# Attention's second product with the exponentials stationary and V moving, its sums put into token order through DRAM

## The chip, the cores and the metric

One Trainium2 chip, all 8 NeuronCores, each with the same program on two of the 16 sequences. The metric is the device time in microseconds of the slowest core. Engines are called PE (TensorE), DVE (VectorE), ACT (ScalarE), POOL (GpSimd) and SP (SyncE, which issues DMAs).

## The reference

A decoder layer in two sub-layers; the change lies in the attention branch of the first. Cut to that:

```python
DILATION_GROUPS = ((128, 1), (512, 4), (2048, 16))   # (window, dilation), 4 heads of 64 each
# per group: q, k, v gathered by residue class t mod dilation, in blocks of 128 queries,
# each block sees its own and the preceding block of keys of its class
scores = q @ k.T / sqrt(64) + alibi, masked
p = exp(scores - max); denom = sum(p)
out = (p @ v) / denom;  lse = max + log(denom)
# over the three groups, for each of 4 head slots:
mix_w = softmax(stack(lses)); att = sum(mix_w * stack(outs))      # (B, S, 256)
branch_a = att @ w_branch_att
```

The kernel leaves out the subtraction of the maximum, so that the mixture of the groups is the sum over the groups of p @ v divided by the sum over the groups of the denominators. S is 2048 and the width 1024; the rest of the layer (pooling branch, gates, output projection, LayerNorms, SwiGLU) is not touched.

## The kernel before, in words

Everything is kept transposed, channels on partitions and tokens along the free dimension (`hT`, `attT`). A sequence runs through `seq_body`: q/k and v of the first group, then `att_all`, then two halves of 1024 tokens each (`half_body`: gates, output projection, LayerNorm, FFN).

`att_all` is an order written out by hand: 26 steps t over six phases (group g, head pair hp), four steps each. In step t it issues first the second product (`out`) of the two pairs of blocks of step t - 2, then the scores of the two pairs of step t, and then, one by one, the exponentials of these scores and the fill units of this step: q/k of the next phase (`qk_units`), v of the next group (`v_units`), in sequence 0 also the modulation (`mod_unit`, L422, 2-column matmuls) and the folding of pooling weights, in the last six steps the projection and the bands of the pooling branch (L746). `scores` (L601) uses 64 rows of the array for each of two heads e_; DVE adds the bias (L615), ACT takes the exponential (L620) into ring buffers in T3 and T4.

`out` (L631) is the second product. For a block of queries and each of its one or two blocks of keys it issues four matmuls with 64 stationary and 128 moving columns, head e_ into partitions 64 e_ and up of one PSUM bank:

```python
for den in range(2):
    for i, (kb, kp, rel) in enumerate(keys):
        for e_ in range(2):
            lh = ones_t[:] if den else aT3.A(kb * 256 + (2 * hp + e_) * 64, [[1, 64]])
            acc(e_, den * 256 + j * 128, lh, pt_ap(NPT * e_ + kp % NPT, rel, [[1, 128]]), ...)
```

So the sums of the exponentials come out 64 times over, one copy for each channel. With 31, 28 and 16 pairs of query and key blocks in the three groups, two head pairs and two sequences there are 300 such sets of four. The results lie channel by token: group 0 is copied to T1 (L514 on ACT, L519 on DVE), groups 1 and 2 are added there with strides of 4 and 16 tokens (L660 on DVE). `norm_units` turns the sums into reciprocals by Ln and Exp on ACT (L670, L671) and multiplies on DVE (L674) into `attT`.

Weights come through a ring of NW = 6 slots, loaded by POOL (L188) as slots come free, in the order of use; SP issues all other DMAs in program order.

## Time and profile before

| | |
|---|---|
| median of 3 runs | 1979.45 us (1978.94 to 1979.69) |
| profiled execution, span of the slowest core (core 2) | 1978.6 us, 0.85 us less than the median of the timed runs |
| spans of the 8 cores | 1974.2 to 1978.6 us |
| busy PE / PEld / DVE / ACT / POOL | 1890.4 (96%) / 990.6 (50%) / 889.0 (45%) / 806.2 (41%) / 140.5 us (7%) |
| of it L631, the second product | 38.5 us with V, 38.4 us with ones |
| chain that ended last | PE 88%, DVE 4%, ACT 3%, issue 3%, DMA 2% |
| DMA | 193.48 MB, 98 GB/s over the span |

The page has one execution, taken on the slowest core; a time of its own besides the span is not given, so the span is set against the median of the timed runs. Matmuls are pipelined: the length of one (219 ns for 128 columns) is from its start to its modelled end, and what one costs in a stream is the distance from start to start. Two matmuls in different parts of the array may run at the same time.

### The profile page before, as it was taken

The numbers are of one execution on the slowest core, as the hardware profiler recorded it, in microseconds if no ns is written. First come the engines' busy times: TensorE is split into PE (matmuls) and PEld (weight loads), VectorE is DVE, ScalarE is ACT, GpSimd is POOL, SyncE is SP. The second block draws the span as 40 slices with busy tenths as digits, with TensorE's granted clock in tenths as the row PEclk, the third lists the DMA queues.
The fourth block names the chain that finished last, engine by engine and source line by source line (L and its number), as shares of the span: only waits on it lengthen the run. The fifth ranks groups of instructions, "written<-read, shape, count | busy, mean of one in ns | idle before, by whom it ended". The sixth has DMA issues, their size and how long they took to land.

```text
span 1978.6 us, 33160 instructions; the slowest of 8 cores (1974.2 to 1978.6 us)
## 1 busy us (share of the span) xinstructions
PE 1890.4 (96%) x11644; PEld 990.6 (50%) x11824; DVE 889.0 (45%) x1446; ACT 806.2 (41%) x1395; POOL 140.5 (7%) x268
## 2 busy tenths in 40 slices
PE   1999999999999999999999999999999999999996
PEld 0666754444446544444455676444444564444444
DVE  0446553552324635524266656355231464552326
ACT  0565442651027427410277644256101642651046
POOL 1101000000000000100000000000000000001000
PEclk9999999999999999999999999999999999999998
DMA  9977553444444575557452124443444457449302
GB/s 193 232 119 127 99 139 65 75 74 73 79 79 90 116 155 118 86 117 156 79 113 60 24 52 114 90 68 64 84 79 71 80 130 164 76 69 155 64 1 86
DMA packets 60113, 193.48 MB, mean 98 GB/s; under 512 B 6960, under 2 KB 9008, under 8 KB 58672
## 3 DMA queue, kind: packets, MB, share of 16 engines
q0 software_dynamic: 38016, 136.20, 40.7%
q1 hardware_dynamic: 21936, 55.14, 8.9%
q8 instruction: 99, 1.62, 0.3%
q14 instruction: 62, 0.51, 0.1%
HBM read 300.24 MB, written 18.87 MB: 161 GB/s over the span
## 4 chain that ended last, share of the span: by engine, by line
PE 88%; DVE 4%; ACT 3%; issue 3%; DMA 2%; DVEq 0%; POOL 0%; ACTq 0%; SPq 0%; POOLq 0%
PE ps L379 65%; PE ps L1113 15%; PE ps L631 2%; DMA T<-xT 1%; PE ps L1144 1%; PE ps L887 1%; DVE T L920 1%; PE ps L601 1%; DVE T L926 1%; DMA wring<-w_ada 1%; PE ps L1140 1%; PE ps L746 1%; PE ps L834 1%; DVE T L1047 1%; DVE T L615 0%
## 5 line engine op out<-in xcount | busy, mean ns | idle before, releaser
L379 PE MATMUL ps<-T,wring 128*128 128x512 bf16 x3134 | 704.0, 379 | 3.9 <-issue 0.6
L379 PEld LDWEIGHTS ps<-T,wring 128*128 128x128 bf16 x3200 | 312.8, 98 | 378.2 <-issue 1.6
L379 PE MATMUL ps<-hT,wring 128*128 128x512 bf16 x1730 | 398.7, 381 | 22.0 <-ACT hT L475 13.8
L1098 ACT ACTIVATE sg_t<-ps 128x512 f32<-128x512 f32 x176 | 103.6, 596 | 528.4 <-PE ps L379 522.7
L1113 PE MATMUL ps<-T,wring 128*128 128x512 bf16 (+1 forms) x1446 | 310.9, 371 | 4.2 <-DVE T L1099 2.8
L1099 DVE TENSOR_TENSOR T<-ps,sg_t 128x512 bf16<-128x512 f32 x176 | 121.0, 691 | 411.1 <-PE ps L379 365.8
L1047 DVE SCALAR_TENSOR_TENSOR T<-ps,GA,T 128x512 f32<-128x512 f32 (+1 forms) x264 | 193.9, 734 | 207.0 <-PE ps L1113 145.5
L379 PEld LDWEIGHTS ps<-hT,wring 128*128 128x128 bf16 x1792 | 172.1, 98 | 220.9 <-issue 24.0
L1113 PEld LDWEIGHTS ps<-T,wring 128*128 128x128 bf16 x1472 | 143.5, 98 | 166.6 <-issue 8.9
L379 PE MATMUL ps<-wring,hT 128*128 128x256 bf16 x1792 | 206.1, 276 | 0.9 <-ACT T L620 0.4
L379 PEld LDWEIGHTS ps<-wring,hT 128*128 128x128 bf16 x1792 | 182.7, 108 | 23.9 <-issue 2.5
L620 ACT ACTIVATE T<-T 128x256 bf16<-128x256 f32 (+1 forms) x232 | 107.5, 478 | 83.8 <-DVE T L615 79.7
L615 DVE TENSOR_TENSOR T<-ps,bias_t 128x256 f32<-128x256 f32 (+1 forms) x232 | 103.1, 499 | 4.6 <-PE ps L601 0.3
L1011 DVE TENSOR_TENSOR t_t<-ps,sg_t 128x512 f32<-128x512 f32 x64 | 44.3, 692 | 132.0 <-PE ps L379 126.1
L1007 ACT ACTIVATE sg_t<-ps 128x512 f32<-128x512 f32 x64 | 37.9, 593 | 143.2 <-PE ps L379 143.2
L660 DVE TENSOR_TENSOR T<-ps,T 128x512 f32<-128x512 f32 x64 | 68.2, 1072 | 59.7 <-PE ps L631 56.7
L926 DVE TENSOR_TENSOR T<-T,st_t 128x512 f32<-128x512 f32 (+1 forms) x136 | 88.0, 656 | 14.1 <-ACT st_t L914 6.6
L920 DVE TENSOR_TENSOR T<-T,st_t 128x512 f32<-128x512 f32 (+1 forms) x136 | 88.4, 654 | 2.4 <-ACT ybs_t L823 1.3
L960 ACT ACTIVATE T<-T,prm 128x512 f32<-128x512 f32 (+1 forms) x72 | 54.3, 764 | 70.9 <-DVE T L926 69.9
L1023 DVE TENSOR_TENSOR t_t<-ps,sg_t 128x512 f32<-128x512 f32 x64 | 44.2, 691 | 60.8 <-PE ps L379 60.8
L1140 PE MATMUL ps<-T,wring 128*128 128x512 bf16 x280 | 63.8, 379 | 0.4
L932 ACT ACTIVATE T<-T,B,G 128x512 bf16<-128x512 f32 x64 | 50.6, 808 | 33.5 <-DVE T L926 33.5
(106 smaller groups left out, 1325.8 us busy)
## 6 DMA issues: line engine op xcount, KB each, us to landing
wring<-w_gate POOLq DMA_DIRECT2D x40, 512.0 KB, 6.8
wring<-w_up POOLq DMA_DIRECT2D x40, 512.0 KB, 7.3
T<-xT SPq DMA_DIRECT2D x32, 512.0 KB, 11.9
wring<-w_down POOLq DMA_DIRECT2D x32, 512.0 KB, 7.3
T<-xT SPq DMA_DIRECT2D x14, 1024.0 KB, 12.2
outT<-T SPq DMA_DIRECT2D x56, 256.0 KB, 3.9
wring<-w_ada POOLq DMA_DIRECT2D x24, 512.0 KB, 12.6
wring<-w_pi POOLq DMA_DIRECT2D x16, 512.0 KB, 6.3
```

Source lines behind the costliest of these rows:

```text
L379: fns = [lambda lhsT=lhsT, rhs=rhs, i=i: nc.tensor.matmul(psum[bank][:, cols[0]:cols[1]], lhsT, rhs, start=(i == 0), stop=(i == n - 1)) fo ...
L615: k.op(DVE, lambda tmp=tmp, src=src, bsrc=bsrc: nc.vector.tensor_tensor(tmp, src, bsrc, ALU.add), reads=[ps_reg[sbk[e_]], r_const], writes ...
L620: k.op(ACT, lambda pt=pt, tmp=tmp: nc.scalar.activation(pt, tmp, AF.Exp), reads=treg, writes=preg)
L660: k.op(DVE, lambda: nc.vector.tensor_tensor(dst, src, dst, ALU.add), reads=[ps_reg[ob]] + aregs, writes=aregs)
L920: k.op(DVE, lambda: nc.vector.tensor_tensor(yap, yap, st_t[:, 2 + 2 * si, 0:w], ALU.subtract), reads=yreg + [r_st[2 + 2 * si]], writes=yreg)
L926: k.op(DVE, lambda: nc.vector.tensor_tensor(yap, yap, st_t[:, 1 + 2 * si, 0:w], ALU.mult), reads=yreg + [r_st[1 + 2 * si]], writes=yreg)
L960: k.op(ACT, lambda: nc.scalar.activation(yap, yap, AF.Identity, bias=prm[:, 3, m:m + 1], scale=prm[:, 2, m:m + 1]), reads=yreg + [r_const] ...
L1047: k.op(DVE, lambda: nc.vector.scalar_tensor_tensor(ydst, psum[bk][:, 0:w], GA[:, gsel, m, b:b + 1], ydst, ALU.mult, ALU.add), reads=[ps_re ...
L1098: k.op(ACT, lambda: nc.scalar.activation(sg_t[:, si, :], psum[bg][:, :], AF.Silu), reads=[ps_reg[bg]], writes=[r_sg[si]])
L1099: k.op(DVE, lambda: nc.vector.tensor_tensor(actT_ap(fl, tt * 512, 512), psum[bu][:, :], sg_t[:, si, :], ALU.mult), reads=[ps_reg[bu], r_sg ...
L1113: k.group([lambda kf=kf: nc.tensor.matmul(psum[bk][:, 0:w], wv(sd, kf, mi * 128, 128), actT_ap(kf, c0, w), start=(kf == 0), stop=(kf == nf ...
L1140: k.group([lambda bk=bk, sl=sl, fo=fo: nc.tensor.matmul(psum[bk][:, :], wv(sl, kk, fo, 128), h2ap(kk, tt), start=(kk == 0), stop=False)], ...
```

## The change

It turns the second product around. The exponentials of a key block (128 keys by 128 queries) are the stationary operand, and V of one head with a column of ones behind it, 65 columns, moves. The result lies token by channel, query on partition, 65 columns for each head and block, 260 for a pair of blocks. V's tile in T3 grows to 16 x 320 (`VB`, four heads of 66 columns), the ones are written by `v_ones` once in a sequence; the exponential buffers go from 8 to 6 for each head (`NPT`).

The three groups have different tokens on a partition, so the sums in T1 change their order between groups: `done` stores each quarter of a head pair to a scratch tensor in DRAM (`attd`) and, behind the fourth, reads the whole back in the order of the next group, all on SP. The groups now run in the order 0, 2, 1 (dilations 1, 16, 4; `GO`), and group 1 takes its blocks so that a step completes 512 tokens in a row (`blk`). In the last group `done` takes the reciprocal of the sums (8 columns) and multiplies on DVE into a bf16 tile, and `turn`, put among the fill units of the same step, brings four blocks of it back to channel by token by matmuls against an identity kept behind the pooling bands, and ACT copies them to `attT`. `norm_units` goes.

The diff, cut:

```diff
+GO = (0, 2, 1)
+VB = 320
+VH = 66
+RS = 2080
-NPT = 8
+NPT = 6
...
-                    copy_evac(eng or k.evac_eng(), aT3.A(gb * 256, [[1, 512]]), psum[bk][:, :], None, [ps_reg[bk]], aT3.R(gb * 256, 512))
+                    copy_evac(eng or k.evac_eng(), aT3.A(gb * VB, [[VB, 2], [VH, 4], [1, 64]]), ps_ap(bk, 0, [[256, 2], [64, 4], [1, 64]]),
+                              None, [ps_reg[bk]], aT3.R(gb * VB, 2 * VB))
...
+        def v_ones():
+            k.op(DVE, lambda: nc.vector.memset(aT3.A(64, [[VB, 16], [VH, 4], [1, 1]]), 1.0), writes=aT3.R(0, 16 * VB))
...
-                    fns.append(lambda: nc.tensor.matmul(psum[ob][64 * e_:64 * e_ + 64, col:col + 128], lh, rh, start=first, stop=final))
+                    fns.append(lambda: nc.tensor.matmul(psum[ob][:, col:col + 65], lh, rh, start=first, stop=final))
...
-                    for den in range(2):
-                        for i, (kb, kp, rel) in enumerate(keys):
-                            for e_ in range(2):
-                                lh = ones_t[:] if den else aT3.A(kb * 256 + (2 * hp + e_) * 64, [[1, 64]])
-                                acc(e_, den * 256 + j * 128, lh, pt_ap(NPT * e_ + kp % NPT, rel, [[1, 128]]), i == 0, i == len(keys) - 1)
+                    for e_ in range(2):
+                        for i, (kb, ks, rel) in enumerate(keys):
+                            acc((2 * j + e_) * 65, pt_ap(e_, ks, rel, [[1, 128]]),
+                                aT3.A(kb * VB + (2 * hp + e_) * VH, [[1, 65]]), i == 0, i == len(keys) - 1)
...
-                k.op(DVE, lambda: nc.vector.tensor_tensor(dst, src, dst, ALU.add), reads=[ps_reg[ob]] + aregs, writes=aregs)
-            return scores, out
+                    k.op(DVE, lambda: nc.vector.tensor_tensor(dst, psum[ob][:, 0:260], dst, ALU.add), reads=[ps_reg[ob]] + aregs, writes=aregs)
+
+            def done(so):
+                o = R0 + so * 520
+                regs = aT1.R(o, 520)
+                st = ph // 2
+                if st < 2:
+                    scr = attd[st][b][hp]
+                    if g == 0:
+                        dst = AP(scr.tensor, scr.offset + so * 512 * 130, [[130, P], [128 * 130, 4], [1, 130]])
+                        src = aT1.A(o, [[130, 4], [1, 130]])
+                    else:
+                        dst = AP(scr.tensor, scr.offset + so * 520, [[RS, P], [1, 520]])
+                        src = aT1.A(o, [[1, 520]])
+                    k.dma(SP, tl_aw[4 * hp + so], [(dst, src)], reads=regs, writes=[r_attd[st][b][hp][so]])
+                    if so == 3:
...
+                        k.dma(SP, tl_ar[hp], [(dst, src)], reads=r_attd[st][b][hp], writes=aT1.R(R0, RS))
+                    return []
+                bi = so % 2
+                k.op(DVE, lambda: nc.vector.reciprocal(rc_t[:, bi, :], aT1.A(o + 64, [[65, 8]])), reads=regs, writes=[r_rc[bi]])
+                k.op(DVE, lambda: nc.vector.tensor_tensor(
+                    atk_ap(bi, 0, [[64, 8], [1, 64]]), aT1.A(o, [[65, 8], [1, 64]]),
+                    rc_t[:, bi, :].unsqueeze(2).broadcast_to([P, 8, 64]), ALU.mult), reads=regs + [r_rc[bi]], writes=atk_regs(bi))
+
+                def turn():
+                    bk = new_bank()
+                    k.group([lambda r=r: nc.tensor.matmul(psum[bk][:, r * 128:(r + 1) * 128], atk_ap(bi, r * 128, [[1, 128]]),
+                                                          bands_t[:, 4 * BW:4 * BW + 128], start=True, stop=True) for r in range(4)],
+                            reads=atk_regs(bi) + [r_bands], writes=[ps_reg[bk]])
+                    copy_evac(ACT, attT[:, hp, so * 512:(so + 1) * 512].rearrange("p (t r) -> p t r", r=4), ps_ap(bk, 0, [[1, 128], [128, 4]]),
+                              None, [ps_reg[bk]], [r_attT[hp][so]])
+                return [turn]
...
                     for pr in (2 * so, 2 * so + 1):
                         parts[po][1](pr)
+                    for f in parts[po][2](so):
+                        fill.insert(min(3, len(fill)), f)
```

How the order of work moves is seen in three places. First PE in step 3 of sequence 0, from the fill units of the step before into the second product (ps is a PSUM bank; T3 holds V and one head's exponentials, T4 the other's). Before, up to the end of the first of four query blocks:

```order
L379 MATMUL ps5<-hT,wring 128x512 x8
L422 MATMUL ps6<-scT_t,wring 128x2 x16
L631 MATMUL ps7<-T3 64x128
L631 MATMUL ps7<-T4,T3 64x128
L631 MATMUL ps7<-T3 64x128
L631 MATMUL ps7<-T4,T3 64x128
L631 MATMUL ps7<-T3,ones_t 64x128
L631 MATMUL ps7<-T4,ones_t 64x128
L631 MATMUL ps7<-T3,ones_t 64x128
L631 MATMUL ps7<-T4,ones_t 64x128
```

With the change, the same place up to the scores (L658 is `out`, L630 the scores, L399 and L441 the lines of the fill units):

```order
L399 MATMUL ps5<-hT,wring 128x512 x8
L441 MATMUL ps6<-scT_t,wring 128x2 x16
L658 MATMUL ps7<-T3 128x65 x2
L658 MATMUL ps7<-T3,T4 128x65 x2
L658 MATMUL ps7<-T3 128x65 x2
L658 MATMUL ps7<-T3,T4 128x65 x2
L658 MATMUL ps0<-T3 128x65 x2
L658 MATMUL ps0<-T3,T4 128x65 x2
L658 MATMUL ps0<-T3 128x65 x2
L658 MATMUL ps0<-T3,T4 128x65 x2
L630 MATMUL ps1<-T2 128x256
```

The eight matmuls of one query block with two key blocks become four, two for each head; the whole stage has 16 where it had 32, at the same place between fill units and scores.

PE, a step of the last group in sequence 0, with a turn (L711) among fill units:

```order
L658 MATMUL ps<-T 128x65 x8
L630 MATMUL ps<-T 128x256 x8
L399 MATMUL ps<-wring,ybs_t 128x256 x4
L399 MATMUL ps<-hT,wring 128x512 x8
L399 MATMUL ps<-wring,ybs_t 128x256 x4
L711 MATMUL ps<-bands_t,T 128x128 x4
L399 MATMUL ps<-wring,ybs_t 128x256 x4
L399 MATMUL ps<-hT,wring 128x512 x8
```

The turn waits for DVE (additions, reciprocal, multiplication) behind the second product of its step; three fill units stand between.

SP in sequence 0, from the load of the pooling weights on, with the change:

```order
L194 DMA sg_t<-w_pgT 128x2048
L194 DMA attd<-T 128x4x130
L194 DMA T<-attd 128x2080
L194 DMA attd<-T 128x4x130 x4
L194 DMA T<-attd 128x2080
L194 DMA attd<-T 128x520
L194 DMA wfold<-u_t 128x2048
L194 DMA attd<-T 128x520
L194 DMA wfold<-u_t 128x2048
L194 DMA attd<-T 128x520 x2
L194 DMA T<-attd 128x4x520
```

Before, only the load of the pooling weights and the stores of folded weights (wfold) stood here; now stores and read-backs of the sums (attd) stand between them, and a read-back waits for the four stores of its head pair.

## Rows read from the trace of the kernel before

**Rows 1.** Windows of attention, sequence 0: us, busy PE, PEld, DVE, ACT, POOL, clock, DMA.

```profile
87.00:114.00 27.00, 26.29 (x344) 15.53 (x346) 14.62 (x29) 18.20 (x36) 3.18 (x6) 1.00 1.01 167
114.00:141.00 27.00, 26.66 (x320) 19.54 (x323) 13.98 (x37) 16.98 (x35) 2.65 (x5) 1.00 0.65 107
```

**Rows 2.** Cores: span and mean granted PE clock.

```profile
core 0: 1974.5 us, clock 0.996
...
core 2: 1978.6 us, clock 0.994
```

**Rows 3.** Groups of PE by shape: count, busy us, mean ns, idle before.

```profile
L379 PE MATMUL ps<-wring,hT 128*128 128x256 bf16 x1792 | 206.1, 276 | 0.9 <-ACT T L620 0.4 <-ACT u_t L514 0.3
...
L631 PE MATMUL ps<-T 128*64 128x128 bf16 x600 | 38.5, 223 | 0.1
...
L422 PE MATMUL ps<-scT_t,wring 128*128 128x2 bf16 x384 | 13.2, 164 | 29.8 <-DMA wring<-w_ada 29.8
...
L746 PEld LDWEIGHTS ps<-bands_t,u_t 128*128 128x128 bf16 x480 | 21.4, 96 | 3.9 <-issue 3.4
```

**Rows 4.** Timeline of PE, one stage of the second product: start, length in us, instructions.

```profile
220.76 5.73 PE L379 MATMUL ps<-wring,hT 128*128 128x256 bf16 x51
...
226.50 0.22 PE L631 MATMUL ps<-T,ones_t 128*64 128x128 bf16 x2
...
226.84 0.22 PE L631 MATMUL ps<-T,ones_t 128*64 128x128 bf16 x2
226.99 0.40 PE L601 MATMUL ps<-T 64*128 64x128 bf16 x8
```

**Rows 5.** Timeline of PE, one unit of 2-column matmuls.

```profile
181.61 0.54 PE L422 MATMUL ps<-scT_t,wring 128*128 128x2 bf16 x16
```

**Rows 6.** Timeline of PE, the pooling bands of one channel group.

```profile
249.72 1.41 PE L746 MATMUL ps<-bands_t,u_t 128*128 128x128 bf16 x30
```

**Rows 7.** Timeline of PE, scores right behind full-array matmuls.

```profile
77.84 0.49 PE L379 MATMUL ps<-wring,hT 128*128 128x256 bf16 x3
78.26 0.61 PE L601 MATMUL ps<-T 64*128 64x256 bf16 x8
```

**Rows 8.** Groups of DVE by line and shape.

```profile
L660 DVE TENSOR_TENSOR T<-ps,T 128x512 f32<-128x512 f32 x64 | 68.2, 1072 | 59.7 <-PE ps L631 56.7
...
L615 DVE TENSOR_TENSOR T<-ps,bias_t 128x256 f32<-128x256 f32 x104 | 39.4, 421 | 0.2 <-issue 0.2
...
L674 DVE TENSOR_TENSOR attT<-T 128x512 bf16<-128x512 f32 x16 | 10.8, 685 | 0.3 <-issue 0.3
...
L428 DVE TENSOR_TENSOR modT<-ps,badaT_t 128x4 f32<-128x4 f32 x24 | 3.8, 158 | 30.8 <-PE ps L422 30.7
```

**Rows 9.** Waits of PE: us in total, times, longest.

```profile
PE ps L746 <- DVE T L660: 2.3, 4, 0.8
...
PE ps L601 <- DVE T L521: 1.2, 2, 0.6
```

**Rows 10.** Timeline of DVE, last copy of head pair 0, first addition of the next group.

```profile
106.31 0.69 DVE L519 COPY T<-ps 128x512 f32<-128x512 f32 x1 [2.81 <-PE ps L601]
...
148.09 2.07 DVE L660 TENSOR_TENSOR T<-ps,T 128x512 f32<-128x512 f32 x2 [7.38 <-PE ps L631]
```

**Rows 11.** DMA queues of the page, and issues: count, KB each, median us to landing.

```profile
q1 hardware_dynamic: 21936, 55.14, 8.9%
...
T<-xT SPq DMA_DIRECT2D x14, 1024.0 KB, 12.2
outT<-T SPq DMA_DIRECT2D x56, 256.0 KB, 3.9
```

**Rows 12.** Weight ring: first and last of 15 loads issued in turn by POOL; landing.

```profile
75.38 0.54 POOL L188 DMA_DIRECT2D wring<-w_ada  x1 [6.92 <-PE ps L379]
...
148.06 0.53 POOL L188 DMA_DIRECT2D wring<-w_ada  x1 [9.06 <-PE ps L631]
...
DMA to landing us min/median/max: 3.8/8.2/18.8
```

More of the change, by code:

```diff
@@ L224, in build_program @@
     wfold = nc.dram_tensor("wfold", [4, P, KC, 256], BF16, kind="Internal").ap()
+    attd = [[[nc.dram_tensor(f"attd{st}{b}{hp}", [S * 130], F32, kind="Internal").ap() for hp in range(2)]
+             for b in range(NB)] for st in range(2)]
     with contextlib.ExitStack() as es:
@@ L289, in build_program, with atk_ap, atk_regs @@
         sgp = sg_t[:].ap[0][0]
+        T1b = T1[:].bitcast(BF16)
+        T1b_pitch = T1b.ap[0][0]
+        r_rc = [Reg(), Reg()]
+        r_attd = [[[[Reg() for _ in range(4)] for hp in range(2)] for b in range(NB)] for st in range(2)]
+        def atk_ap(i, off, dims):
+            return AP(T1b.tensor, T1b.offset + 2 * 5120 + i * 512 + off, [[T1b_pitch, P]] + [list(d) for d in dims])
+        def atk_regs(i):
+            return aT1.R(5120 + i * 256, 256)
         def t4b(off, dims):
@@ L329, in build_program @@
         tl_pg = Tl(k.sem("dpg"))
+        tl_aw = [Tl(k.sem(f"daw{i}")) for i in range(8)]
+        tl_ar = [Tl(k.sem(f"dar{i}")) for i in range(2)]
         tl_h = [Tl(k.sem(f"dh{i}")) for i in range(8)]
@@ L404, in emit_consts0 @@
             k.op(DVE, lambda: nc.vector.memset(onesm[:], 1.0 / D), writes=[r_ones])
-            k.op(DVE, lambda: nc.vector.memset(ones_t[:], 1.0), writes=[r_ones])
             k.op(DVE, lambda: nc.vector.memset(eps_t[:], LN_EPS / (ALPHA * ALPHA)), writes=[r_ones])
@@ L589, in att_parts, with blk, slot @@
             qkr = aT2.R(qo, 4096)
+            R0 = hp * RS
+            def blk(pr, j):
+                return (2 * (pr % 2) + j) * 4 + pr // 2 if g == 1 else 2 * pr + j
+            def slot(pr):
+                return (8 * ph + pr) % NPT
             def scores(pr):
-                gb2 = 2 * pr
-                ws = [256 if ((gb2 + j) % nb) < nb - 1 else 128 for j in range(2)]
+                ws = [256 if (blk(pr, j) % nb) < nb - 1 else 128 for j in range(2)]
                 sbk = [new_bank(), new_bank()]
@@ L618, in soft @@
                         tmp = aT4.A(ti * 512 + j0 * 256, [[256, nj], [1, w]])
-                        pt = pt_ap(sidx, j0 * 256, [[256, nj], [1, w]])
+                        pt = pt_ap(e_, slot(pr), j0 * 256, [[256, nj], [1, w]])
                         k.op(ACT, lambda pt=pt, tmp=tmp: nc.scalar.activation(pt, tmp, AF.Exp), reads=treg, writes=preg)
@@ L646, in out @@
[L646 removed]
+                o = R0 + pr * 260
+                dst, aregs = aT1.A(o, [[1, 260]]), aT1.R(o, 260)
                 if g == 0:
[L648 to L659 removed]
@@ L660, in out @@
-                k.op(DVE, lambda: nc.vector.tensor_tensor(dst, src, dst, ALU.add), reads=[ps_reg[ob]] + aregs, writes=aregs)
-            return scores, out
-        def norm_units(hp):
-            out = []
-            for q in range(4):
-                no, do = hp * 4096 + q * 512, hp * 4096 + 2048 + q * 512
-                def f(do=do):
-                    dv, ar = aT1.A(do, [[1, 512]]), aT1.R(do, 512)
-                    k.op(ACT, lambda: nc.scalar.activation(dv, dv, AF.Ln), reads=ar, writes=ar)
-                    k.op(ACT, lambda: nc.scalar.activation(dv, dv, AF.Exp, scale=-1.0), reads=ar, writes=ar)
-                def f2(no=no, do=do, q=q):
-                    k.op(DVE, lambda: nc.vector.tensor_tensor(attT[:, hp, q * 512:(q + 1) * 512], aT1.A(no, [[1, 512]]), aT1.A(do, [[1, 512]]), ALU.mult),
-                         reads=aT1.R(no, 512) + aT1.R(do, 512), writes=[r_attT[hp][q]])
-                out.append((f, f2))
-            return out
@@ L682, in att_all @@
+            return scores, out, done
+        def att_all(b, fills):
+            parts = [att_parts(b, ph) for ph in range(6)]
+            vnext = {ph: v_units(GO[ph // 2 + 1], ACT) for ph in (1, 3)}
             for t in range(26):
@@ L1274, in seq_body @@
         def seq_body(b, bg):
+            v_ones()
             if b == 0:
@@ L1322, in seq_body @@
             bd = [p1_band_units(g, 0, DVE if g > 1 else None) for g in range(4)]
-            nu = norm_units(0)
             last = spread(pj[0] + pj[1] + bd[0] + pj[2] + bd[1] + pj[3], 6)
-            for i in range(4):
-                last[2 + i].append(nu[i][0])
-                if i < 3:
-                    last[3 + i].append(nu[i][1])
             if b > 0:
@@ L1332, in seq_body @@
                     fills[i] = [f for j, f_ in enumerate(fills[i]) for f in [f_] + late[j]]
-            att_all(fills + last)
+            att_all(b, fills + last)
             if b == 0:
                 emit_derived2()
-            n1 = norm_units(1)
-            tail = bd[2] + bd[3]
-            run(tail, [n1[0][0], nu[3][1], n1[1][0], n1[0][1], n1[1][1]], 1)
-            bg = [n1[2][0], n1[3][0], n1[2][1], n1[3][1]]
-            bg = half_body(b, 0, bg)
+            run(bd[2] + bd[3])
+            bg = half_body(b, 0, [])
             return half_body(b, 1, bg)
```

92 lines of the change are left out of this document (43 added, 49 removed).

## The prediction

> **What bounds the kernel now.** I read the page's busy shares first, where TensorE (PE) is busy nearly throughout and VectorE (DVE) and ScalarE (ACT) less than half, then attention stretch by stretch, the cores' spans, and last single stages of PE. In the first two phases of attention of sequence 0 PE works 26.29 and 26.66 of 27 us, DVE about 14, ACT about 17 to 18 [rows 1]; some matmul records are missing, so PE is nearer to full than that. So attention too is bound by PE's instruction stream: what leaves that stream leaves the time, and what leaves DVE or ACT is worth only the waits that it causes. The spans differ by clock: core 0 ran 1974.5 us at 0.996 of full clock, core 2, the profiled one, 1978.6 at 0.994 [rows 2]. The sum is made against core 2's span; the median of the timed runs, 1979.45, is 0.85 us above it, and I carry that over unchanged.
>
> **The change, part by part.**
>
> *Matmuls of the second product.* Before, each pair of a head's block and a key block takes four 128-column matmuls of two heads, two with V and two with ones as the 64-column stationary operand: 600 with V [rows 3] and, by the same loop, as many with ones. Two heads run at once in two halves of the array: from the second to the last start of one stage six pairs take 226.84 - 226.50 = 0.34 us, so a pair costs 57 ns [rows 4]. 600 pairs x 56.7 ns = 34.0 us.
>
> After, each becomes one full-array matmul per head with 65 moving columns, whose last column is the sum: 600 of them, each with a new 128x128 stationary operand. No row has 65 columns. From below, a 2-column matmul with a load of its own for each takes (0.54 - 0.164) / 15 = 25 ns, 0.164 being the profile's length of a single one [rows 3, 5]; from above, the 57 ns of a 128-column pair. In between, 256 columns, again each with its own load, take (5.73 - 0.276) / 50 = 109 ns [rows 3, 4], that is 106.7 at 2.4 GHz plus 2.4. I take 65 / 2.4 + 2.4 = 29.5 ns. That the load stays hidden behind so short a stream is seen in the pooling stage: by its code 16 matmuls of 128 columns and 14 of 16 columns, a load for each, take 1.41 us [rows 6]; 16 x 55.7 leaves (1.41 - 0.17 - 0.89) / 14 = 25 ns for the short ones, no more than the 2-column ones, so load and stream overlap and the longer one counts. 600 x 29.5 = 17.7 us (15.0 at 25 ns, 34 at 57).
>
> A recommendation speaks against this: the Trainium skill, TensorEngine Tiling (Array Packing), "When to Use Tiling", advises, where the moving side would have 64 columns or fewer, to swap the operands and tile the columns twofold, which is the shape that the kernel leaves; by it the turn would gain nothing. For the V part alone the rows agree: two heads cost 57 ns as a tiled pair and 59 turned, 0.7 us more over 300. The gain is in the ones products, 300 pairs x 57 = 17 us, that a 65th column replaces.
>
> *Change of tiling.* The last 256-column matmul ahead of a tiled stage starts at 220.76 + 5.73 - 0.276 = 226.21, its successor could start at 226.32 and starts at 226.42: 0.1 us lost. From the last pair (226.84 + 0.057) to the scores at 226.99 another 0.09 [rows 4]. From the full array straight to the scores it is the same once: 77.84 + 0.49 - 0.276 + 0.109 = 78.16 against 78.26 [rows 7]. Turned, the stage is full-array like the work ahead of it, so one of its two changes goes: 24 stages x 2 sequences, and once more in the last two steps of each, which have no scores: 52 x 0.094 = 4.9 us.
>
> *Turning back.* Two sequences x 2 head pairs x 4 quarters x 4 matmuls of 128 columns = 64 x 55.7 ns = 3.6 us added, full-array between full-array work.
>
> *DVE and ACT.* The 64 additions of 128x512 with strided writes take 1072 ns; the new ones have 260 contiguous columns, next to the 421 ns of a 128x256 addition, so 0.43 us. The 16 multiplications (685 ns) stay, each with a reciprocal of 8 columns ahead of it (0.16 us, by the 158 ns of a tiny DVE operation) [rows 8]. The 16 pairs of Ln and Exp leave ACT, 16 copies come. All of it is behind PE; if that cover went, DVE would still have less to do than before. Two waits of PE move. Four waits on the slow additions, 2.3 us, should go, since each pair of additions gets 1.3 us shorter. But the scores of a new phase wait for the evacuation of its last q/k unit, which a long stage of the second product covered; two such waits cost 1.2 us now [rows 9]. The stage shrinks from 32 slots to 16 (0.47 us), in the phases with one key block to 8 (0.24), so some six more waits of 0.5 us may come: + 3 us. Net + 0.7. The ones for V's 65th column, two small DVE memsets, and V's strided evacuation cost nothing that PE sees.
>
> *Through DRAM.* Eight times 512 x 130 x 4 numbers (1.06 MB) are stored and read back. A store waits on DVE or ACT, a read-back on its four stores, and behind it on SP stand the next head pair's stores, the load of the pooling weights, the stores of the folded weights and later x: all have several us. The earliest user is DVE's addition of the next group; came the data late, DVE's bias additions would queue behind it, and behind these the exponentials and PE. In sequence 0 the last copy of head pair 0 starts at 106.31, the first addition of the next group at 148.09 [rows 10]: 41 us. A 256 KB store lands in 3.9 us, a 1 MB load in 12.2 [rows 11]: with the waits between them some 17 us, and 25 if the load takes 19, as the slowest ring load does [rows 12], so the wait is hidden. The bytes compete with weights: SP's queue moved 55.14 MB in 8.9% of the 16 engines' span, 176 us, so 313 GB/s [rows 11]. From 87 to 141 us the engines are taken 1.01 and 0.65 [rows 1]: 9.5 us free, 4.3 MB new, 13.6 us of work. The 4 us of lag are covered: 15 ring loads are issued from 75.38 to 148.06, one per 5.2 us, some four ahead of use, 21 us, and land in 8.2 us [rows 12].
>
> **The sum.** -34.0 + 17.7 - 4.9 + 3.6 + 0.7 = -17 us; 1979.45 - 17 = **1962.5 us**.
>
> **Rivals.**
>
> *Load and stream add up.* If a 128x128 load cannot hide behind 65 columns, a slot is 25 + 27 = 52 ns, 31.2 us: the sum becomes -3.4, **1976.0 us**. Against it stands the pooling stage, where 16-column matmuls with loads take 25 and not 32 ns [rows 6]. The Trainium skill, TensorE: Matmul & The Clock Gate, "Back-to-back issue gap", gives 81 ns for a load and a matmul of 128 columns in a stream, which would mean such an addition. This trace does not agree: it has 109 ns for 256 columns with a load each [rows 4]. 9%.
>
> *The load itself is the bound: slower.* A full-array load is 96 ns long in the profile [rows 3]. If two could not follow each other faster, 600 x 96 = 58 us, and the time is 1979.45 + 58 - 34 - 4.9 + 3.6 + 0.7 = **2003 us**. The place is the 48 stages; it decides from a slot of 58 ns on, where 600 slots eat the 34.0 + 4.9 - 4.3 us that go. For it speaks only that length, against it the 25 ns at which 2-column matmuls with such loads follow each other [rows 5]. 5%.
>
> *The engines are too full.* One mean packet of SP's queue takes 176 us x 16 / 21936 = 128 ns of an engine [rows 11]. A group-0 store has 520-byte rows, 4096 in a sequence; at 128 ns each they want 33 us instead of 7, and the first 54 us of attention would lag by 30, of which the ring covers 13; at 64 ns nothing is lost. At the middle PE of sequence 0 waits some 9 us for weights: **1971.5 us**. 12%.
>
> *DVE holds PE.* The turn waits for two additions, reciprocal and multiplication: 0.86 + 0.85 = 1.7 us, covered by two or three units of PE work. If DVE comes as late as it does now for the pooling stage, 0.6 us each [rows 9], 16 turns cost 9 us: **1972 us**. 8%.
>
> **How the numbers follow.** The forecast has 66%: most of its terms are counted, and the one estimated price has two rows against its dear end. A measurement of this kernel tells about 0.2%, 4 us, from no change. The forecast, the full engines and the late DVE lie below that: faster 0.86. The added loads end at its edge: same 0.09. The bound by loads: slower 0.05. The range goes down to 1956: slots of 25 ns (2.7 us) and core 2's lost clock coming back, up to 4 us by the distance to core 0. Up it takes in the full engines and DVE to **1975**; only the two cases of loads lie outside.
>
> **What would show it.** A slot of 29 to 30 ns in the new stage; no gap ahead of it and 0.09 behind; additions of 0.43 us; no waits for read-backs, which land within 25 us; few DVE waits ahead of the turns. Slots near 52 or 96 make the forecast wrong, as do waits on weights between 87 and 200 us, or a granted clock that falls in more stretches than now.

## The result, and the profile after

The changed kernel takes **1989.58 us** (median of 5 runs) against 1979.45 of the kernel before: the ratio is 1.005, with a 95% interval of 1.0037 to 1.0063. It is slower by 10 us; 17 us less were forecast. Below, times are medians of undisturbed runs (executions in which one die ran at a visibly lower clock are left out); the expectations, written before, sometimes carry a median over all runs, up to 2 us higher. Ratios are always to the kernel before, run on the same chip. The experiments ran on five chips, on which the kernel before took 1978.9 to 1980.7 us; where two runs of different chips are set side by side, a difference of one or two us can be the chips', and the ratios are the better measure.

The spans and clocks of the cores, to set beside [rows 2], and SP's queue on the page, beside [rows 11]:

```profile
core 0: 1987.2 us, clock 0.990
...
core 2: 1975.5 us, clock 0.992
```

```profile
q1 hardware_dynamic: 35376, 72.19, 11.8%
```

In the profiled execution cores 0 and 2 are the slowest and the fastest, 12 us apart (4.4 before). SP's queue moves 17 MB more in 13440 packets more.

The terms on PE came as forecast. The groups of the changed kernel that answer to [rows 3, 8] (columns as there):

```profile
L679 DVE TENSOR_TENSOR T<-ps,T 128x260 f32<-128x260 f32 x64 | 27.3, 427 | 81.7 <-PE ps L658 70.4 <-PE ps L630 7.8
L658 PE MATMUL ps<-T 128*128 128x65 bf16 x600 | 26.6, 193 | 0.7 <-DVE T L643 0.4
...
L711 PE MATMUL ps<-bands_t,T 128*128 128x128 bf16 x64 | 6.2, 219 | 5.8 <-DVE T L801 3.4 <-DVE T L705 2.4
```

The additions take 0.43 us, where they took 1.07. One stage on PE's timeline, to set beside [rows 4]:

```profile
114.39 1.91 PE L399 MATMUL ps<-wring,hT 128*128 128x256 bf16 x16
116.14 0.65 PE L658 MATMUL ps<-T 128*128 128x65 bf16 x16
116.72 0.56 PE L630 MATMUL ps<-T 64*128 64x256 bf16 x8
```

Sixteen matmuls in (0.65 - 0.193) / 15 = 30 ns each (29.5 forecast). The last full-array matmul starts at 114.39 + 1.91 - 0.278 = 116.02, the stage 0.12 us later, about one slot of 256 columns: there is no gap ahead of it, and one of 0.1 us behind.

The loss lies in attention of sequence 0. Core 0 in windows that answer to [rows 1] (PE busy, PEld, DVE, ACT, POOL, clock, DMA):

```profile
87.00:114.00 27.00, 26.95 (x288) 14.91 (x287) 14.62 (x32) 18.95 (x40) 3.16 (x6) 1.00 1.03 158
114.00:141.00 27.00, 14.06 (x166) 10.44 (x165) 6.77 (x21) 6.88 (x16) 1.58 (x3) 0.84 0.86 150
141.00:168.00 27.00, 27.00 (x235) 19.03 (x232) 7.29 (x23) 14.62 (x33) 2.11 (x4) 0.90 0.99 164
```

PE stands for 12.9 us, and then runs at half clock (1.2 GHz) for a while. Of the lost clock in these windows, 27 x (0.16 + 0.10) = 7.0 us, the larger part falls while PE stands, where it costs nothing: the granted clock is 0.50 from 134 to 146 us, and PE starts again at 140.7. Eight matmuls of 512 columns ahead of the stop and behind it:

```profile
125.89 1.89 PE L399 MATMUL ps<-hT,wring 128*128 128x512 bf16 x8
...
141.13 3.57 PE L399 MATMUL ps<-hT,wring 128*128 128x512 bf16 x8
```

What the stop costs in all is read against the run without the way through DRAM (below), on the same core: the scores that start at 123.42 us here are 2.1 us behind those there, the next scores, at 149.43, 17.8 us. That is 15.6 us, 12.9 of standing and 2.7 of half clock. What PE waits for, from the waits of PE and of DVE in sequence 0:

```profile
PE ps L441 <- DVE T L538: 12.9, 1, 12.9
PE ps L630 <- ACT u_t L533: 2.6, 2, 1.5
PE ps L711 <- DVE T L801: 1.7, 1, 1.7
PE ps L711 <- DVE T L705: 1.2, 1, 1.2
```

```profile
DVE ybs_t L826 <- DMA sg_t<-w_pgT: 15.9, 1, 15.9
```

DVE waits for the pooling weights, and what stands behind them on DVE keeps PE. SP's timeline says why they are late, before and then after:

```profile
68.39 0.33 SPq L188 DMA_DIRECT2D sg_t<-w_pgT  x1
```

```profile
90.54 10.60 SPq L194 DMA_DIRECT2D attd<-T  x3
101.24 6.68 SPq L194 DMA_DIRECT2D sg_t<-w_pgT  x1
108.07 1.42 SPq L194 DMA_DIRECT2D attd<-T  x1
139.61 0.33 SPq L194 DMA_DIRECT2D T<-attd  x1
140.09 2.12 SPq L194 DMA_DIRECT2D attd<-T  x3
```

The load is issued at 101.24 and not, as before, at 68.39, since three stores of sums that wait for PE's steps stand ahead of it; its issue takes 6.68 us and it lands 35.3 us after it (12.1 before), at 136.6. The read-back follows at 139.61.

In sequence 1 nothing of this happens. From its first scores to the first product with `attT`, core 0's timeline has 172.9 us before and 170.2 after: 2.7 us gained, where the terms on PE say 8.8. So there were three theories: **A**, the order on SP makes transfers late; **B**, the stores of sums fill the 16 DMA engines whatever the order; **C**, PE loses to new waits, the turns' among them, at the end of attention.

### The profile page after: what moved, and what is told of

It is laid out like the page before. It is cut to its first block, busy times and chain, and to the rows that moved or that the text cites. A ratio compares the mean times of both kernels' runs of the same rounds, so it can differ in the third digit from the quotient of the medians.

```text
span 1987.2 us, 32314 instructions; the slowest of 8 cores (1975.5 to 1987.2 us)
## 1 busy us (share of the span) xinstructions
PE 1890.6 (95%) x11288; PEld 983.2 (49%) x11288; DVE 843.9 (42%) x1431; ACT 781.0 (39%) x1343; POOL 139.8 (7%) x268
## 4 chain that ended last, share of the span: by engine, by line
PE 88%; DMA 5%; ACT 2%; DVE 2%; issue 2%; DVEq 0%; POOL 0%; ACTq 0%; SPq 0%; POOLq 0%
PE ps L399 65%; PE ps L1155 15%; PE ps L1182 2%; DMA sg_t<-w_pgT 2%; DMA T<-xT 1%; PE ps L1186 1%; PE ps L929 1%; PE ps L876 1%; DMA wring<-w_ada 1%; PE ps L630 1%; DMA wfold<-u_t 1%; PE ps L788 1%; PE ps L658 1%; DVE T L962 0%; DVE T L643 0%
## 5 line engine op out<-in xcount | busy, mean ns | idle before, releaser
L399 PE MATMUL ps<-T,wring 128*128 128x512 bf16 x3200 | 708.9, 379 | 0.0
L399 PEld LDWEIGHTS ps<-T,wring 128*128 128x128 bf16 x3200 | 312.7, 98 | 378.5 <-issue 2.2
L399 PE MATMUL ps<-hT,wring 128*128 128x512 bf16 x1792 | 410.9, 382 | 14.9 <-ACT hT L494 14.1
L399 PEld LDWEIGHTS ps<-hT,wring 128*128 128x128 bf16 x1792 | 172.5, 98 | 221.5 <-issue 24.5
L399 PE MATMUL ps<-wring,hT 128*128 128x256 bf16 x1792 | 209.9, 278 | 1.4 <-ACT attT L533 1.4
L399 PEld LDWEIGHTS ps<-wring,hT 128*128 128x128 bf16 x1792 | 183.7, 108 | 26.0 <-issue 4.2
L648 ACT ACTIVATE T<-T 128x512 bf16<-128x512 f32 (+1 forms) x200 | 101.1, 522 | 72.1 <-DVE T L643 71.0
L643 DVE TENSOR_TENSOR T<-ps,bias_t 128x512 f32<-128x512 f32 (+1 forms) x200 | 97.6, 547 | 1.5 <-PE ps L630 0.3
L533 ACT CAST T<-ps 128x512 bf16<-128x512 f32 x80 | 46.6, 583 | 46.7 <-PE ps L399 43.6
## 6 DMA issues: line engine op xcount, KB each, us to landing
T<-xT SPq DMA_DIRECT2D x14, 1024.0 KB, 10.2
```

What stands on the lines that cost most here:

```text
L399: fns = [lambda lhsT=lhsT, rhs=rhs, i=i: nc.tensor.matmul(psum[bank][:, cols[0]:cols[1]], lhsT, rhs, start=(i == 0), stop=(i == n - 1)) fo ...
L643: k.op(DVE, lambda tmp=tmp, src=src, bsrc=bsrc: nc.vector.tensor_tensor(tmp, src, bsrc, ALU.add), reads=[ps_reg[sbk[e_]], r_const], writes ...
L648: k.op(ACT, lambda pt=pt, tmp=tmp: nc.scalar.activation(pt, tmp, AF.Exp), reads=treg, writes=preg)
```

## Experiments: where the 20 us are

**The pooling weights ahead of all stores.**

```diff
             folds = fold_units() if b == 0 else []
+            if b == 0:
+                folds[0]()
...
-                        extra = folds[:1] + extra + folds[1:2]
+                        extra = extra + folds[1:2]
```

> The changed kernel with one edit: the load of the pooling weights (1 MB, sequence 0) is issued ahead of all stores of the sums on SP. Theory A, the order on SP: the 12.9 us for which PE waits behind DVE's preparation of these weights go, and with them most of the 13.65 us at half clock that follow on core 0, which cost some 6.8 us: 1989.6 - 13 - 3 to 7 = 1970 to 1974. Theory B, crowded DMA engines whatever the order: the next transfer of sequence 0 comes late instead (the stores of the folded weights, or the ring), and no more than 4 us are won: 1985 or above. Theory C, the end of attention, where DVE holds the turns and the clock falls, eats the gain: it is not touched by this edit; sequence 1 keeps its 2.6 us instead of 8.5.

(Its 6.8 us for the half clock count the standing too; 2.7 fall on work.) 1989.1 us, ratio 1.0047 (1.0034 to 1.0060): nothing won. The load was issued at 68.7 and kept nobody waiting, but now DVE waited for the read-backs:

```profile
DVE T L679 <- DMA T<-attd: 30.2, 2, 15.8
```

```profile
89.84 15.33 SPq L194 DMA_DIRECT2D attd<-T  x4
144.00 0.33 SPq L194 DMA_DIRECT2D T<-attd  x1
144.47 7.68 SPq L194 DMA_DIRECT2D attd<-T  x4
172.03 0.33 SPq L194 DMA_DIRECT2D T<-attd  x1
```

The first four stores are out at 105 and have landed at 144, 39.1 us after the last one's issue; head pair 1's four, ready from 109 to 135, go out only behind that. Theory A falls as the main cause; B stands.

**The stores of folded weights issued by ACT**, with the load ahead:

```diff
-                            k.dma(SP, tl_f[m2 % 2], [(wfold[m2], stg)], reads=[aU[m2 % 2]], writes=[r_fold[m2]])
+                            k.dma(ACT, tl_f[m2 % 2], [(wfold[m2], stg)], reads=[aU[m2 % 2]], writes=[r_fold[m2]])
```

> The edit of the run with the load ahead, and besides the four stores of folded weights issued by ACT, which also writes what they store, so that they no longer stand behind a read-back on SP. Theory A: ACT's wait of 6.0 us for the landing of such a store, ahead of the last phase of attention, goes too, PE stops less and the clock falls less at 238 and 252 us: 4 to 8 us under the run with the load ahead, 1964 to 1968. Theory B: the stores land as late as before in the crowded engines, ACT waits as long, and the two runs differ by under 2 us. Theory C: as above, nothing changes.

1991.3 us, 1.0059 (1.0046 to 1.0072): no gain, as B has it. The Trainium skill, DMA: Bandwidth & Descriptors, "Issuing engines are not separate DMA queues", says that transfers run on the same 16 engines whoever issues them; this run agrees.

**No way through DRAM at all.**

```diff
-                    k.dma(SP, tl_aw[4 * hp + so], [(dst, src)], reads=regs, writes=[r_attd[st][b][hp][so]])
-                    if so == 3:
+                    if so == 4:
```

> The changed kernel without the stores of the sums and without the read-backs; the three groups are so added in different token orders, and the time is that of the change without its way through DRAM. Theories A and B: everything that was lost in sequence 0 comes back, whatever in the DRAM way had lost it; what is left are the terms on PE, -17 us against the kernel before, less what the turns' waits cost: 1962 to 1968. Theory C, the loss at the end of attention: the waits for DVE ahead of the turns and the half clock at about 1190 us stay, sequence 1 wins 2.6 us and not 8.5, sequence 0 no more: 1970 to 1975.

1968.7 us, 0.9943 (0.9929 to 0.9958). So the way through DRAM costs 20 us, and 11 us of the forecast 17 are there without it. The time lies between the range of A and B and that of C: most of the loss comes back, and C has a share in the rest. Its queues between 85 and 170 us:

```profile
q0 software_dynamic: 2980, 10.72, 77.7%
q1 hardware_dynamic: 288, 1.05, 3.2%
```

The ring alone takes 78% of the engines: with SP's queue and instructions some 82%, so about 15.6 us of 85 are free on this core (11 on core 0).

**The kernel before, its pooling weights issued late.**

```diff
-            k.dma(SP, tl_pg, [(sg_ap(0, 2048), ...)], writes=r_sg)
+            k.dma(SP, tl_pg, [(sg_ap(0, 2048), ...)], reads=aT1.R(1024, 512), writes=r_sg)
```

> The kernel before, whose load of the pooling weights now waits for the third quarter of head pair 0's sums in group 0, so that it is issued at about 101 us as in the changed kernel, but with no stores of sums in the DMA queue. If the late issue alone makes the loss, DVE waits and PE stops for some 10 us: 1990. If late issue and full engines are needed together (a landing in 35.3 us where before it was 12.1), the load is there at about 115 us, ahead of DVE's use at 122: 1979.5, no change.

1979.3 us, 0.9998 (0.9987 to 1.0008): the late issue alone costs nothing.

**The same bytes in fewer packets.** With the load ahead, group 0's stores get rows of 2080 bytes instead of 520, then of 1040:

```diff
-                        dst = AP(scr.tensor, scr.offset + so * 512 * 130, [[130, P], [128 * 130, 4], [1, 130]])
-                        src = aT1.A(o, [[130, 4], [1, 130]])
+                        dst = AP(scr.tensor, scr.offset + so * 520, [[RS, P], [1, 520]])
+                        src = aT1.A(o, [[1, 520]])
```

> The run with the load ahead, and the stores of group 0 written with rows of 2080 bytes, one for each partition, instead of four of 520; the same bytes move, in a token order that does not fit group 2, so only the time counts. Theory B1, the packets: 4096 packets of 520 bytes take some 80 ns of an engine each whatever their length, 20 us of all 16 engines in a stretch that has 15 free. With a quarter of them the stores land in 5 to 12 us instead of 22.7, the read-backs are there ahead of DVE's additions, and the time comes to the 1968 us of the kernel without the way through DRAM, plus at most 5: 1968 to 1973. Theory B2, the order on SP: the second read-back is late because its stores are issued behind the first read-back; with rows of any length something of it stays, 1978 to 1985. If it is the bytes and not the packets, nothing changes: 1988 or above.

1970.6 us, 0.9957 (0.9938 to 0.9977).

```diff
+                        dst = AP(scr.tensor, scr.offset + so * 512 * 130, [[260, P], [256 * 130, 2], [1, 260]])
+                        src = aT1.A(o, [[260, 2], [1, 260]])
```

> The run with the load ahead, and the stores of group 0 in rows of 1040 bytes, two blocks of a partition in one, the same bytes in half the packets, in a token order that does not fit group 2. Between 4096 packets in a sequence (1990.4 us) and 1024 (1972.3) stand 2048. Theory B1, packets: two thirds of the packets that were taken away give two thirds of the time, or more where the waits end early: 1972 to 1979. If only the row's length against some bound counts, not the number of packets, it is 1990 or 1972 and nothing between.

1972.4 us, 0.9973 (0.9960 to 0.9986): packets of 520, 1040 and 2080 bytes give 1989.1, 1972.4 and 1970.6. Half the packets already win nearly all: on the profiled core one of DVE's waits for read-backs, 7.7 us, is left. The intervals of the last two overlap, so the times alone do not tell the number of packets from a bound on the row's length; the first read-back, which goes out at 144.0, 123.5 and 114.2 us, has a step at each of the two. The DMA view between 85 and 170 us, for 4096, 2048 and 1024 packets in turn (total packets, MB, mean; then SP's queue with its share of the engines):

```profile
DMA packets 7019, 12.88 MB, mean 152 GB/s; under 512 B 435, under 2 KB 4525, under 8 KB 6881
...
q1 hardware_dynamic: 4360, 3.19, 25.9%
```

```profile
DMA packets 5656, 15.49 MB, mean 182 GB/s; under 512 B 508, under 2 KB 2556, under 8 KB 5390
...
q1 hardware_dynamic: 2748, 5.03, 20.0%
```

```profile
DMA packets 4819, 16.09 MB, mean 189 GB/s; under 512 B 528, under 2 KB 528, under 8 KB 4552
...
q1 hardware_dynamic: 2004, 5.83, 20.9%
```

In the same time the engines move 12.9, 15.5 and 16.1 MB. From the first and the last: 85 us x 16 engines are 1360 us; 0.259 x 1360 = 352 = 4360 p + 3.19 m, and 0.209 x 1360 = 284 = 2004 p + 5.83 m give p = 60 ns for a packet and m = 28 us for a MB. An estimate: it makes 22.5% of the middle run, where 20.0% was measured. A packet of 520 bytes then takes 75 ns, and 4096 of them 75 x 4096 / 16 = 19 us of all engines, more than the 15.6 that are free; 1024 of 2080 bytes take 7.6. The estimate is rough: worked out in the same way for each of the eight cores, with both runs from one core, it gives 47 to 77 ns for 520 bytes, 26 to 64 of them independent of the length, so 12 to 20 us for the 4096.

The first read-back is issued where the four stores have landed, so its issue is the landing. SP's timeline with rows of 2080 bytes:

```profile
89.44 15.29 SPq L194 DMA_DIRECT2D attd<-T  x4
114.19 0.32 SPq L194 DMA_DIRECT2D T<-attd  x1
114.65 23.16 SPq L194 DMA_DIRECT2D attd<-T  x4
145.22 0.32 SPq L194 DMA_DIRECT2D T<-attd  x1
```

114 instead of 144 us; nobody waits for it. Issue order and bytes are the same, so with engines as full as here it is the packets, as B has it. The Trainium skill, DMA: Bandwidth & Descriptors, "Why small descriptors are slow (HBM only)", has an overhead of some 3 cycles for each packet beside one for each 32 bytes. By this alone 520 bytes are 17 + 3 cycles and 2080 are 65 + 3, so that four times longer rows would save an estimated 15%. These runs do not agree: by their estimate it is 4 x 75 against 119 ns, and 4 x 47 against 109 on the core with the cheapest packets.

**Order again.** The load ahead, and the first read-back issued behind the third store of the next head pair instead of ahead of its first:

```diff
-                    if so == 3:
...
-                        k.dma(SP, tl_ar[hp], [(dst, src)], reads=r_attd[st][b][hp], writes=aT1.R(R0, RS))
+                    for h_ in ([so - 2] if hp == 1 and so >= 2 else []):
...
+                        k.dma(SP, tl_ar[h_], [(dst, src)], reads=r_attd[st][b][h_], writes=aT1.R(h_ * RS, RS))
```

> The run with the load ahead, and the first read-back of each change of order is issued behind the third store of the next head pair instead of ahead of its first; so these stores no longer wait for the landing of the first four. Theory B2: the stores of head pair 1, issued at 144 to 152 us though their sums are there from 105 to 135, go out as they are ready, the second read-back lands some 20 us earlier, and DVE's second wait of 14.5 us goes with PE's part of it, some 8 us, and the clock's: 1990 - 8 - 3 = 1979. Theory B1: the engines are full until 145 us and the stores of head pair 1 now compete with those of head pair 0: the first read-back comes later by what the second gains, 1986 to 1992.

1986.5 us (one run; no interval), as B1 had it: DVE's waits for read-backs are 32.4 us, where they were 30.2. And besides with the modulation loads spread late:

```diff
-                    nm = 4 if ph == 0 else 3
+                    nm = (1, 2, 3, 5, 5)[ph]
```

> As the run with the stores first, and the 16 modulation loads of 512 KB that run beside attention in sequence 0 are spread over its first five phases as 1, 2, 3, 5, 5 instead of 4, 3, 3, 3, 3: four loads fewer ahead of 150 us, at 74.5% of 85 us for 19 loads some 3.3 us of all engines each, 13 us. Theory B1: the engines have the room that the stores lack, 20 us wanted where 15 were free, and most of the waits for read-backs go: 5 to 12 us under the run with the stores first. Theory B2: no change by more than 3 us.

1987.0 us, 1.0041 (1.0012 to 1.0070). DVE's wait for read-backs fell to 13.9 us, but PE now waited 6.7 us for modulation weights: the work was only shifted inside a stretch whose engines are taken to 1.03 to 1.11 from 87 to 141 us. The forecast gain of 5 to 12 us was wrong.

## Experiments: what gives it back

**The turns one step later**, without the way through DRAM:

```diff
+                for f in held:
+                    fill.insert(min(1, len(fill)), f)
...
-                    for f in parts[po][2](so):
-                        fill.insert(min(3, len(fill)), f)
+                    held = parts[po][2](so)
...
-            run(bd[2] + bd[3])
+            run(bd[2][:1] + held + bd[2][1:] + bd[3])
```

> The kernel without the way through DRAM (1968 us, the groups added in different token orders), and each turn moved from among the fill units of its own step behind the first fill unit of the next step, the last one behind the first unit of pooling bands. Theory C, DVE holds the turns: the waits of 1.7 and 1.2 us in each sequence go, and the stretch at half clock behind them, 6.8 us in each sequence, shrinks: 2 x (2.9 + 0 to 3.4) under it, 1956 to 1962. Rival: PE finds another wait in the same place, since the pooling bands of these steps wait for DVE as well, and the half clock stays: within 2 us of 1968.

1964.3 us (two runs), 4.4 under 1968.7, or 4.0 with each set against the kernel before on its own chip. Theory C is right in kind and not in size: it had 5.8 us at least. In sequence 1 of core 0 the turns' waits of 1.7 and 1.2 us are gone, but two others of 1.4 and 1.3 us for DVE have come (ahead of a fill unit and of the pooling bands), and the half clock near the end stays (0.89 of full between 1150 and 1180 us, with and without the edit).

**Room for the stores.** Eight of the modulation loads go from attention of sequence 0 to the gates behind it:

```diff
-            mods = [lambda it=it: mod_unit(it) for it in range(8, 24)] if b == 0 else []
+            mods = [lambda it=it: mod_unit(it) for it in (8, 9, 10, 11, 20, 21, 22, 23)] if b == 0 else []
...
-                    nm = 4 if ph == 0 else 3
+                    nm = (0, 2, 2, 2, 2)[ph]
...
-            run(d1)
+            for i, u in enumerate(d1):
+                u()
+                if b == 0 and hf == 0 and i % 2 == 1:
+                    mod_unit(12 + i // 2)
+            if b == 0 and hf == 0:
+                emit_derived2()
```

With the read-back late, as above:

> The run with the stores first (load ahead, first read-back behind the third store of the next head pair), and 8 of the 16 modulation loads taken out of attention of sequence 0 into the gates of its first half, where the engines are taken to 0.47; the other 8 come as 0, 2, 2, 2, 2. Theory B1, full engines: 8 loads of some 3.3 us of all engines each, 26 us, leave a stretch that lacks some 10 us; the waits for read-backs go, and the time comes near that of the kernel without the way through DRAM: 1968 to 1973. Theory B2, what waits for what on SP: the waits stay at about half their size, 1978 to 1983.

1979.5 us, 0.9993 (0.9984 to 1.0003): 7 us better, not the 13 to 18 that B1 had. It is what B2 had, and so is the wait for read-backs on the profiled core, 16.8 us where it was 32.4. With the later turns too:

> As the run with 8 modulation loads taken out, and each turn moved one step later. Without the way through DRAM the later turn gave 3.9 us (1968.0 to 1964.1). If the two causes add up: 1964 to 1969. If the wait ahead of the turns is only covered by other waits here, no more than 1 us under the run with the modulation loads taken out.

1975.1 us, 0.9972 (0.9961 to 0.9983): the turns give 4.4 us here as well. With the read-backs where the change has them, and the turns as in the change:

> As the run with 8 modulation loads taken out, but with the read-backs where the change has them, ahead of the next head pair's stores. Theory B1: with room in the engines the stores land in 10 to 15 us, and the order matters little: within 3 us of it. Theory B2: head pair 1's stores wait for head pair 0's landings as before and the second read-back comes late: 5 to 10 us above it.

1976.4 us, 0.9976 (0.9965 to 0.9986): 3.1 us under the run with the stores first, where B2 had 5 to 10 above it. So B2 is out, and the order that I had changed was the better one. With the turns later too:

> The changed kernel with three edits: the load of the pooling weights ahead, 8 modulation loads moved to the gates, the turns one step later; the read-backs where the change has them. If the two causes, full engines in sequence 0 and the turns' waits in both, add up, 3.9 us under the 1976.5 of the same without the later turns: 1971 to 1974, under both kernels. If the turns' waits are only replaced by others: 1975 to 1977.

**1965.7 us, 0.9934 (0.9921 to 0.9948): faster than both kernels**, and 10.7 us under the run before it (8.3 by the ratios), more than the turns' 4.4. There core 0, the slowest with 1975.1 us, still waited 6.4 us behind a late read-back, and core 1 without such a wait of PE had 1967.9; here DVE waits for no read-back on any core. The later turns cannot have removed this wait: the first turn comes at 199 us, and up to it both kernels issue the same work, yet the first read-back goes out at 116 to 123 us on the eight cores there and at 112 to 116 here. The two runs are of different chips; whether chip or execution makes this difference is not shown, so some 4 us of the 8.3 are not the edit's. The order matters, the other way than I had thought: on one chip the run with the stores first is 3.1 us slower, and its two read-backs of group 0 go out at 126 and 157 us against 118 and 149 (medians of the cores). That head pair 1's stores take room from head pair 0's is the likely reason, but I only argue it. SP's timeline and the windows of the fastest run:

```profile
88.61 16.08 SPq L194 DMA_DIRECT2D attd<-T  x4
113.48 0.33 SPq L194 DMA_DIRECT2D T<-attd  x1
113.96 18.51 SPq L194 DMA_DIRECT2D attd<-T  x4
142.99 0.33 SPq L194 DMA_DIRECT2D T<-attd  x1
```

```profile
87.00:114.00 27.00, 26.27 (x241) 14.80 (x241) 14.28 (x29) 19.09 (x41) 1.58 (x3) 1.00 1.04 133
114.00:141.00 27.00, 25.55 (x261) 20.05 (x258) 9.34 (x27) 14.16 (x32) 1.58 (x3) 1.00 1.01 155
141.00:168.00 27.00, 26.84 (x223) 15.39 (x222) 11.07 (x31) 16.24 (x37) 2.64 (x5) 1.00 0.90 207
```

PE is busy nearly throughout again, at full clock, with the same stores of 520-byte rows; the engines stay full up to 141 us, but what comes late is not waited for.

Three controls. The kernel before with the same loads moved:

> The kernel before with the same 8 modulation loads moved out of attention. It has no waits for weights or transfers inside attention of sequence 0 beyond some tenths of a us, so what moves is hidden: 1979.5, within 2 us. If it gets faster by more, part of what the moved loads give the changed kernel is not due to the sums' way through DRAM.

1982.3 us, 1.0005 (0.9996 to 1.0014), on a chip that takes 1980.7 for the kernel before: no gain, so the moved loads help the changed kernel alone. The loads that stay, as 0, 0, 2, 3, 3:

> As the run before, and the 8 modulation loads that stay in attention come as 0, 0, 2, 3, 3 instead of 0, 2, 2, 2, 2, so that two fewer lie beside the stores of group 0. Theory B1: the engines are still taken to 1.13 and 0.91 between 87 and 141 us, so the last wait for a read-back (6.4 us of PE on core 0) gets shorter: 1 to 5 us less. Rival: the loads that come later make PE wait for them instead (6.7 us in the run with the modulation loads spread late): no change or 1 to 4 us more.

1970.4 us, 0.9958 (0.9944 to 0.9972): 4.7 us worse; on core 0 ACT now waits 10.2 us for a store of folded weights to land, and PE 5.8 us for ACT. The rival was right, with another transfer. And the pooling weights put back where the change has them:

> The fastest run (8 modulation loads moved, turns one step later, 1965.8 us) with the load of the pooling weights back where the change has it, behind the first stores of sums on SP. Theory A, the order on SP costs by itself: DVE waits for this load again and 5 to 13 us are lost: 1971 to 1979. Theory B1: the late load was only late because the engines were full, with room it lands in some 12 to 20 us, ahead of DVE's use at about 122: within 2 us of 1965.8. Moving it ahead of the stores gave nothing (1990.4 against 1989.6) while the engines were full, which speaks for B1.

1966.4 us, 0.9938 (0.9925 to 0.9950): with room the load, issued at 99.7, lands in 13.1 us and keeps nobody waiting. The first wait that the trace of the changed kernel shows was a symptom.

## Why the prediction was wrong

*Matmuls, tiling, turning back, additions*: right. 30 ns where 29.5 stood, 0.43 us where 0.43 stood, gap gone ahead of the stage and kept behind. Both rivals about the loads of weights into the array are out.

*Through DRAM*: this step failed, the overlap "so the wait is hidden". "A 256 KB store lands in 3.9 us", the price taken for these stores, came from rows of another shape; with 520-byte rows and full engines the fourth landed after 39.1 us (the run with the load ahead, as what follows). Then "with the waits between them some 17 us, and 25 if the load takes 19": from the last copy (104.3) to the landed read-back (152.0) it took 48 us, and DVE was ready for it at 136. "All have several us", said of what stands behind a read-back on SP, was wrong for the next head pair's stores, and for the pooling weights too (15.9 us of DVE), which in fact stand ahead of the first read-back, behind three stores. The sum had 0 us for the way through DRAM; it is 20 (1989 against 1968.7). The bytes were counted rightly, 13.6 us of work by SP's mean rate, but that rate belongs to packets of 2.5 KB on average [rows 11].

*The rival with full engines*, at 12%: right in the cause and the place, wrong in what waits and in the price. It had a packet between 64 and 128 ns; the estimate from the runs is 75, and 47 to 77 over the cores. What failed was its threshold, "at 64 ns nothing is lost": it gave the ring's four loads of lead to the stores. The ring did keep its lead; the late ones were the transfers of SP's queue, and a chain of two landings, four stores and then a read-back, has no lead. And the stop of PE cost the clock too: 12.9 us of wait and 2.7 of clock on core 0.

*Waits, + 0.7*: too small. Waits of PE in sequence 1, core 0, before and then after, 1030 to 1215 us:

```profile
PE ps L746 <- DVE T L660: 1.1, 2, 0.8
PE ps L601 <- ACT T L514: 0.7, 1, 0.7
PE ps L601 <- DVE T L521: 0.6, 1, 0.6
```

```profile
PE ps L630 <- ACT T L533: 1.9, 3, 0.9
PE ps L711 <- DVE T L801: 1.7, 1, 1.7
PE ps L630 <- DVE T L643: 1.2, 2, 0.6
PE ps L711 <- DVE T L705: 1.2, 1, 1.2
PE ps L630 <- DVE T L801: 1.1, 2, 0.8
```

With the smaller rows of both lists 4.0 us became 7.8. The scores wait where the longer stage had covered the evacuation, as forecast; the turns wait 2.9 us, part of the rival "DVE holds PE", which I had kept out of the sum. The last stretch of attention also lost its clock, before and then after:

```profile
1180.00:1200.00 20.00, 17.71 (x236) 15.12 (x233) 16.39 (x29) 10.43 (x23) 1.06 (x2) 1.00 0.36 65
```

```profile
1180.00:1200.00 20.00, 16.89 (x190) 13.48 (x189) 14.54 (x31) 9.00 (x18) 1.06 (x2) 0.85 0.33 92
```

Of 20 x 0.15 = 3.0 us, too, a part falls on waits of PE: 48 matmuls of 256 columns that start at 1196.34 take 7.64 us, where the 48 at 1181.59 take 5.41, 2.2 us more. So -8.8 + 3.8 + 2.2 = -2.8, against 2.7 gained. Sequence 0 has the same waits of the turns. The whole: 1962.5 forecast + 20 for DRAM + 4.4 for the turns' place = 1987, measured 1989. Without both it is 1964.3, with both mended 1965.7. That these come so near to 1962.5 is in part luck: on core 0 the run without both gains 12.1 us of the 17 (span 1974.5 to 1962.4, granted clock 0.996 to 0.993), and only between the slowest cores 15.5 (1978.6 to 1963.1, clock 0.994 to 0.993). Core 2's lost clock, which the range let come back, did not; core 0 lost clock in its turn.

## What to carry to other kernels

Price a transfer by its packets, and only from rows with packets of the same size; where the engines are nearly full, add its engine time to the time they are already taken, and do not lend it the lead of another queue. A chain of stores and read-back is as late as each of its landings, and the first late transfer that a trace shows may be only the first in line: moving it shows the next. Then look for work on the DMA engines that can go elsewhere, here eight loads into a stretch taken to 0.47; with the order of the stores left alone it was worth some 14 us (ratio 1.0047 to 0.9976), more than any reordering. And set runs side by side on one chip: the last waits here came and went with the chip or the execution.

## What was not expected of the hardware

A 520-byte packet to DRAM took an estimated 75 ns of an engine, of which 60 do not depend on its length (47 to 77 and 26 to 64 over the cores); halving the packets raised what the full engines moved from 152 to 182 GB/s. With the engines full, a single issue on SP took 6.68 us (0.44 with room) and a 1 MB load 35.3 us (13.1 with room). And a stop of PE is paid twice: after 12.9 us of standing the first 5.4 us of work ran at 1.2 GHz, 2.7 us more.
